# Third stage of a transformer layer's expert block: two PSUM banks per unit, one addition for both tiles, weighting by four blocks, x2 joined in the last group

**Profiler page.** The page is one execution under the profiler, slowest core; times in us unless marked ns, Lnnn a source line. Parts: engine busy times, 40 slices in busy tenths (PEclk is TensorE's granted clock), DMA queues, the critical chain, the costliest instruction groups (busy, mean ns, idle before and its releaser), DMA issues.

```text
span 4144.5 us, 68649 instructions
## 1 busy us (share of the span) xinstructions
PE 3902.2 (94%) x25123; PEld 3823.2 (92%) x25123; DVE 3103.3 (75%) x4273; ACT 1057.3 (26%) x1096; POOL 1372.6 (33%) x947
## 2 busy tenths in 40 slices
PE   7999999999999998999999999999998989999988
PEld 7889888898899998989999999999998989999988
DVE  6877877788776413477869999996788878888785
ACT  3222222232223112222233333332212222222211
POOL 3333333333334443465642222222133323323220
PEclk9999999999999998999999999999999999999999
DMA  7998989979978986876769999999688887887884
GB/s 284 315 341 307 325 291 351 335 274 345 344 247 290 345 311 227 281 263 229 249 242 387 386 377 392 381 389 385 244 333 309 310 314 292 325 312 296 322 302 150
DMA packets 451447, 1285.21 MB, mean 310 GB/s; under 512 B 34128, under 2 KB 258128, under 8 KB 343120
## 3 DMA queue, kind: packets, MB, share of 16 engines
q1 hardware_dynamic: 372336, 876.99, 59.6%
q0 software_dynamic: 46080, 335.56, 20.9%
q10 hardware_dynamic: 32832, 70.07, 4.4%
HBM read 1070.18 MB, written 345.75 MB: 342 GB/s over the span
## 4 chain that ended last, share of the span: by engine, by line
PE 45%; DVE 17%; issue 16%; DMA 11%; POOL 5%; SPq 3%; ACT 1%; DVEq 1%; POOLq 0%; ACTq 0%
PE ST L1732 17%; PE PA L1489 16%; PE ST L1822 9%; DMA w_raw<-w_all 6%; POOL w_lo L590 5%; DVE w_lo L1319 4%; DMA u_rows<-u_out 4%; DVE xg L1023 3%; DVE PA L1400 2%; PE ST L1797 2%; SPq L389 1%; DVE a_st L1360 1%; DVE u_out L926 1%; DVE acc L1386 1%; DVE wt_hi L1363 1%
## 5 line engine op out<-in xcount | busy, mean ns | idle before, releaser
L590 POOL TENSOR_TENSOR w_lo<-w_raw,w_hi 128x512 fp32r<-128x512 f32 x612 | 841.1, 1406 | 1243.4 <-ACT w_hi L645 1243.4
L645 ACT ACTIVATE w_hi<-w_raw 128x2048 fp32r<-128x2048 f32 x368 | 703.4, 1912 | 1451.7 <-PE ST L1822 634.5
L1822 PE MATMUL ST<-wt_hi,w_hi 128*128 128x384 f32 x2048 | 698.9, 341 | 77.2 <-DVE acc L1386 74.4
L1822 PE MATMUL ST<-wt_lo,w_hi 128*128 128x384 f32 x2048 | 695.4, 340 | 0.0
L1822 PE MATMUL ST<-wt_hi,w_lo 128*128 128x384 f32 x2048 | 694.6, 339 | 0.0
L1319 DVE TENSOR_TENSOR w_lo<-w_raw,w_hi 128x2048 fp32r<-128x2048 f32 x213 | 487.3, 2288 | 189.0 <-ACT w_hi L645 189.0
L618 POOL DMA_INDIRECT rows<-v_rows,v_idx x160 | 331.8, 2074 | 813.4 <-DVE PA L1400 783.2
L1489 PE MATMUL PA<-h_hi,w_hi 128*128 128x272 f32 x2496 | 546.3, 301 | 6.4 <-POOL w_lo L590 6.4
L1489 PE MATMUL PA<-h_hi,w_lo 128*128 128x272 f32 x2496 | 527.0, 293 | 0.0
L1489 PE MATMUL PA<-h_lo,w_hi 128*128 128x272 f32 x2496 | 526.4, 293 | 0.0
L1732 PE MATMUL ST<-h_hi,w_hi 128*128 128x384 f32 x1408 | 509.6, 362 | 5.9 <-DVE w_lo L1319 4.3
(11 more groups left out here) (271 smaller groups left out, 6293.2 us busy)
## 6 DMA issues: line engine op xcount, KB each, us to landing
w_raw<-w_all SPq DMA_DIRECT2D x368, 1024.0 KB
u_in<-w_all SPq DMA_DIRECT2D x128, 1024.0 KB, 8.5
u_rows<-u_out SPq DMA_DIRECT2D x512, 256.0 KB, 7.4
v_rows<-w_all SPq DMA_DIRECT2D x128, 1024.0 KB, 9.1
a_scr<-gb ACTq DMA_DIRECT2D x128, 192.0 KB
g_scr<-g_st ACTq DMA_DIRECT2D x24, 1024.0 KB, 12.0
a_st<-a_scr SPq DMA_DIRECT2D x15, 1536.0 KB, 8.4
gl_st<-g_scr SPq DMA_DIRECT2D x15, 1536.0 KB
```

The source lines that it names most:

```text
L590: ins = pool.tensor_tensor(w_lo[:, slot, cols], raw[:, slot, cols], w_hi[:, slot, cols].bitcast(F32), ALU.subtract)
L645: act.activation(w_hi[:, slot, :], raw[:, slot, :], ACT.Copy).then_inc(hi_ready, 1)
L1822: last = mm(PD[k], a, r_[b][:, c, :], start=(c == 0 and y == 0), stop=(c == GRP - 1 and y == 2))
```

**Starting point.**

| what | value |
|---|---|
| median of three runs | 4139.95 us |
| profiled execution, its span | 4146.39 us, 4144.5 us |
| mean granted TensorE clock | 0.973 |
| busy: PE, DVE, ACT, POOL | 94%, 75%, 26%, 33% of the span |
| third stage, by its first and last matmul | about 2951 to 4141 us |
| L1822, three kinds of matmuls, 2048 each | 698.9, 695.4, 694.6 us |
| L1822, waits on DVE acc L1386 | 74.4 us in 18 waits, longest 14.7 |
| L1319 split, one | 2.29 us |
| L1400 gathered row, one | 2.35 us |
| L1386 addition of one tile, one | 0.55 us |
| L1360, L1363, L1365 of `prep`, one of each | 0.55, 0.36, 0.56 us |
| ACT rounding of a unit (L645), one | 1.91 us |
| 1024 KB per weight block; a_st and gl_st 1536 KB each | |

**Computes.**

```python
def peer(h, w_pq, sub_k1, sub_k2, u_tab, v_tab):
    def blk(xb):
        # ... top-k keys give idx (token, head, 16 experts) and scores sc
        g = jax.nn.softmax(sc, axis=-1)
        ue = u_tab[idx]
        ve = v_tab[idx]
        a = jnp.einsum('td,thkd->thk', xb, ue).astype(f32)
        wgt = (g * jax.nn.gelu(a, approximate=False)).astype(xb.dtype)
        return jnp.einsum('thk,thkd->td', wgt, ve)

    x = x + merged @ p['w_out']          # x2
    h2 = rms_norm(x, p['norm2_g'])
    x = x + peer(h2, p['peer_wq'], p['peer_k1'], p['peer_k2'], p['peer_u'], p['peer_v'])
```

**Patch.** A unit's two tiles go to two PSUM banks, those of the next unit to the other two, and one addition takes both tiles. The weighting of a group is done in two halves of four blocks: multiplication on VectorE, rounding on ScalarE, subtraction on VectorE. SyncE issues `load_ag` after the load of the group's sixth unit, no longer after the eighth's. A second gathered row of a unit comes after the split. x2 is loaded two tiles at a time and added in the last group, not in the last but one; the transposition of the gathered sum and its taking back move into the last group; the outputs are stored in pairs. Clearings of `acc_g` become a first product without addition.

```diff
+        PB = [ST[:, 2:4, 0:NT], ST[:, 0:2, 0:NT]]
+        PB_end = [ST[:, 2:4, NT:NT + P], ST[:, 0:2, NT:NT + P]]
...
-            for x in (0, 2, 1, 7)[:max(c - GRP, 0)]:
+            for x in (0, 7, 1, 6)[:max(c - GRP, 0)]:
...
-            sp.wait_ge(w_prepped, GRP)
+            sp.wait_ge(w_prepped, 2)
             for s in a_stored:
                 sp.wait_ge(s, 16 * GRP + 1)
             load_ag(1)
+            def load_unit(g, n):
+                sp.wait_ge(lo_ready, g * GRP + (n + 1 + U_PV))
+                load_w(g * (GRP // 2) + (U_PV // 2 + 1 + n // 2), n % 2)
+
             for n in range(GRP):
-                sp.wait_ge(lo_ready, n + 1 + U_PV)
-                load_w(U_PV // 2 + 1 + n // 2, n % 2)
-            for s in a_stored:
-                sp.wait_ge(s, 16 * NU // 2 + 1)
-            sp.wait_ge(w_prepped, 2 * GRP)
-            load_ag(2)
+                load_unit(0, n)
+                if n == 5:
+                    for s in a_stored:
+                        sp.wait_ge(s, 16 * NU // 2 + 1)
+                    sp.wait_ge(w_prepped, 4)
+                    load_ag(2)
             with sp.Fori(1, NGRP - 2) as g:
                 for n in range(GRP):
-                    sp.wait_ge(lo_ready, g * GRP + (n + 1 + U_PV))
-                    load_w(g * (GRP // 2) + (U_PV // 2 + 1 + n // 2), n % 2)
-                sp.wait_ge(w_prepped, g * GRP + 2 * GRP)
-                load_ag(g + 2)
-            sp.wait_ge(acc_b_turned, 1)
+                    load_unit(g, n)
+                    if n == 5:
+                        sp.wait_ge(w_prepped, g * 2 + 4)
+                        load_ag(g + 2)
+
+            def load_x2(n):
+                sp.dma_start(gb[:, :, :], x2_scr[2 * n:2 * n + 2, :, 0:NT].rearrange("a p n -> p a n")).then_inc(xr_loaded, 16)
+
+            def store_y(d0, d1):
+                sp.wait_ge(acc_added, 2 + (NGRP - 1) * GRP + (d1 + 1) // 2 + d1 // KD)
+                sp.dma_start(y_t[d0:d1].rearrange("a p n -> p a n"), acc[:, d0:d1, :]).then_inc(y_stored, 16)
+
+            load_x2(0)
+            sp.wait_ge(acc_b_turned, 2)
             sp.dma_start(xg_res[:, :, :], x2_scr[:, :, NT:T].rearrange("c p n -> p c n")).then_inc(xg_loaded, 16)
-            for n in range(2 * GRP - 2):
-                sp.wait_ge(lo_ready, (NGRP - 2) * GRP + n + 1 + U_PV)
-                load_w((NGRP - 2) * (GRP // 2) + U_PV // 2 + 1 + n // 2, n % 2)
-                for d in (2 * n, 2 * n + 1):
-                    if d < KD:
-                        if d >= 2:
-                            sp.wait_ge(xr_taken, d - 1)
-                        sp.dma_start(gb[:, d % 2, :], x2_scr[d, :, 0:NT]).then_inc(xr_loaded[d % 2], 16)
-            sp.wait_ge(acc_g_added, 2)
-            for d in range(KD):
-                sp.wait_ge(acc_added, 2 + (NGRP - 1) * KD + d + 1)
-                sp.dma_start(y_t[d], acc[:, d, :]).then_inc(y_stored, 16)
-            sp.wait_ge(y_stored, 16 * KD)
+            for n in range(GRP):
+                load_unit(NGRP - 2, n)
+            for n in range(GRP):
+                if n < GRP - 2:
+                    load_unit(NGRP - 1, n)
+                if n:
+                    sp.wait_ge(xr_taken, n)
+                    load_x2(n)
+                if n == 3:
+                    sp.wait_ge(acc_g_added, 2)
+                if n >= 3:
+                    store_y(2 * (n - 3), 2 * (n - 2))
+            for d0, d1 in ((10, 12), (12, 14), (14, 15), (15, 16)):
+                store_y(d0, d1)
+            sp.wait_ge(y_stored, 16 * (GRP + 1))
...
-            with act.Fori(0, NV // 2 - 1) as v:
-                for n in range(2):
-                    act.wait_ge(tile_done, v * 4 + (2 * n + 2 + 4 * NA))
-                    hi(v + (U_PV // 2 + 1), n)
+            def v_halves(g, b, more, his):
+                for n in range(his):
+                    act.wait_ge(tile_done, g * KD + (2 * n + 2 + 4 * NA))
+                    hi(g * (GRP // 2) + (U_PV // 2 + 1 + n // 2), n % 2)
+                    if more and n in (3, 4):
+                        c = slice(4 * (n - 3), 4 * (n - 2))
+                        act.wait_ge(w_multed, g * 2 + (n - 2))
+                        act.activation(wt_hi[1 - b][:, c, :], a_st[:, c, :], ACT.Copy).then_inc(w_cast, 1)
+
+            with act.Fori(0, NGRP // 2 - 1) as v:
+                for b in range(2):
+                    v_halves(v * 2 + b, b, True, GRP)
+            v_halves(NGRP - 2, 0, True, GRP)
+            v_halves(NGRP - 1, 1, False, GRP - 2)
...
-            def prep(parity, c):
-                a = a_st[:, c, :]
-                own.by(V.tensor_tensor(a.rearrange("p (b n) -> p b n", n=GB), a.rearrange("p (b n) -> p b n", n=GB),
-                                       gl_st[:, :, c, :], ALU.mult))
-                settle()
-                own.by(V.tensor_copy(wt_hi[parity][:, c, :], a))
-                settle()
-                V.tensor_tensor(wt_lo[parity][:, c, :], a, wt_hi[parity][:, c, :].bitcast(F32), ALU.subtract).then_inc(w_prepped, 1)
+            def weigh(h):
+                c = slice(4 * h, 4 * h + 4)
+                a = a_st[:, c, :].rearrange("p c (b n) -> p c b n", n=GB)
+                return V.tensor_tensor(a, a, gl_st[:, :, c, :].rearrange("p b c n -> p c b n"), ALU.mult)
+
+            def weighed_lo(parity, h):
+                c = slice(4 * h, 4 * h + 4)
+                V.tensor_tensor(wt_lo[parity][:, c, :], a_st[:, c, :], wt_hi[parity][:, c, :].bitcast(F32), ALU.subtract)\
+                    .then_inc(w_prepped, 1)
...
-            def add(q, d, k, first):
-                dve.wait_ge(tile_done, q + (2 * KD + 1))
+            def add(q, n, first, k=None):
+                d = slice(2 * n, 2 * n + 2) if k is None else slice(2 * n + k, 2 * n + k + 1)
+                part = PB[n % 2] if k is None else PB[n % 2][:, k:k + 1, :]
+                dve.wait_ge(tile_done, q * 2 + (4 * NA + (2 if k is None else k + 1)))
                 if first:
-                    V.tensor_copy(acc[:, d, 0:NT], PD[k]).then_inc(acc_added, 1)
+                    V.tensor_copy(acc[:, d, 0:NT], part).then_inc(acc_added, 1)
                 else:
-                    V.tensor_tensor(acc[:, d, 0:NT], PD[k], acc[:, d, 0:NT], ALU.add).then_inc(acc_added, 1)
-
-            def residual(d):
-
-                dve.wait_ge(xr_loaded[d % 2], 16 * (d // 2 + 1))
-                dve.wait_ge(acc_added, (NGRP - 2) * KD + (d + 3))
-                V.tensor_tensor(acc[:, d, 0:NT], gb[:, d % 2, :], acc[:, d, 0:NT], ALU.add).then_inc(xr_taken, 1)
+                    V.tensor_tensor(acc[:, d, 0:NT], part, acc[:, d, 0:NT], ALU.add).then_inc(acc_added, 1)
+
+            def residual(n):
+
+                dve.wait_ge(xr_loaded, 16 * (n + 1))
+                dve.wait_ge(acc_added, (NGRP - 2) * GRP + (n + 3))
+                V.tensor_tensor(acc[:, 2 * n:2 * n + 2, 0:NT], gb[:, :, :], acc[:, 2 * n:2 * n + 2, 0:NT], ALU.add)\
+                    .then_inc(xr_taken, 1)
 
             def gather_add(x, v):
 
@@ -1397,20 +1436,27 @@
                 dve.wait_ge(row_loaded[j % NG], v * (16 * LOOP_SLOTS // NG) + 16 * (j // NG + 1))
                 dve.wait_ge(row_taken, v * LOOP_SLOTS + j)
                 col = slot(j) if x < SB else v * LOOP_SLOTS + slot(j)
-                V.scalar_tensor_tensor(acc_g, rows[j % NG][:, :], w_g[:, bass.ds(col, 1)], acc_g, ALU.mult, ALU.add)\
-                    .then_inc(row_taken, 1)
+                if x in (0, SB):
+                    V.tensor_scalar(acc_g, rows[j % NG][:, :], w_g[:, bass.ds(col, 1)], None, ALU.mult).then_inc(row_taken, 1)
+                else:
+                    V.scalar_tensor_tensor(acc_g, rows[j % NG][:, :], w_g[:, bass.ds(col, 1)], acc_g, ALU.mult, ALU.add)\
+                        .then_inc(row_taken, 1)
...
+            def b_back(n):
+
+                dve.wait_ge(acc_b_turned, n % 2 + 1)
+                dve.wait_ge(tile_done, 3 * KD + (2 * n + 2 + 4 * NA))
+                V.tensor_copy(acc[:, 8 * (n % 2):8 * (n % 2) + 8, B0:A0].rearrange("p (a b) n -> p a b n", b=4),
+                              PB_end[n % 2].rearrange("p a (b n) -> p a b n", n=BT))
...
                 parity = g0 % 2
                 for n in range(GRP):
-                    for k in range(2):
-                        q = g * KD + (2 * n + k)
-                        dve.wait_ge(acc_added, q + 1)
-                        add(q, 2 * n + k, k, first)
-                        if k == 0 and more and 3 <= n < 7:
-                            if n == 3:
-                                dve.wait_ge(al_loaded, g * 16 + 16)
-                                dve.wait_ge(gl_loaded, g * 16 + 16)
-                            prep(1 - parity, 2 * (n - 3))
-                            prep(1 - parity, 2 * (n - 3) + 1)
+                    q = g * GRP + n
+                    dve.wait_ge(acc_added, q + 1)
+                    if last:
+                        dve.wait_ge(xr_taken, n + 1)
                     if pre and n in pre:
```

(131 more changed lines are left out.)

**Effect.** The kernel now needs 2.9% more time.

The changed kernel takes 4260.79 us (median of 4 runs, 4251.99 to 4271.42), the kernel before beside it 4140.88 us. The ratio is 1.0291, with a 95% interval of 1.0272 to 1.0310: 120 us slower. The profiled execution has a span of 4269.6 us.

What follows compares the result with a forecast made beforehand. TensorE was taken to bound the third stage. A loss of 14 us at each of 14 loads (196 us), less 125 us lost before, gave about 70 us longer, taken as 65: 4205 us, range 4110 to 4245.

Steps and rivals of the forecast that it cites:

- TensorE is what ends, and a late weight load loses 7.1 us per group: Third stage, kernel before: TensorE sets the end, 66.6 us per eight units; 73.62 us pass, 7.1 lost to one late load.
- one unit earlier: SyncE's queue: the change puts the 3 MB one unit earlier, but ahead of a weight load needed two units earlier.
- SyncE stops at the sixth unit until the weighting's last subtraction, 7.5 us after that unit's matmuls: SyncE's queue, third stage: only about 7.5 us after the sixth unit's matmuls do the 3 MB go out, then the weights.
- The weights behind land some 15 us later: Group boundary: 4.2 MB and about 1.5 MB of gathered rows, at roughly 385 GB/s, land some 15 us after issue.
- the term for the transfers: Group boundary: the 15 us landing time within the forecast's 10 us of wait per load.
- In the last two groups 33 us are lost, and the change removes them: Last two groups, before: 157.85 us for 15 units needing 124.8; x2 additions, late xg_res load and transposition's wait would go.
- 5 us taken off for transfers that might share better: Final sum: about 70 us longer was taken as 65, since transfers may share better than one behind the other.
- If the weight load overtakes the 3 MB, the time is about 4040 us: SyncE's queue: weights landing within 5 us of issue make the boundary free, winning most of 125 us; no separate chance.

**Why the prediction was right in direction and wrong in size.**

The main cause: two loads of together 3 MB (a_st and gl_st, for the group after next) are issued behind the load of the group's sixth unit, not behind the eighth's, and so stand ahead of the weights of the next group's first unit in SyncE's queue. TensorE waits for these weights about 14 us in each of 14 groups and then restarts at half clock. The changed kernel took 4260.79 us, the kernel before beside it 4140.88. With the place of the two loads put back alone and all else of the change kept, it was 4081.94 us, the kernel before beside it 4146.88. The new place alone, put into the kernel before, gave 4294.39 us in one run.

- **TensorE is what ends, and a late weight load loses 7.1 us per group.** Right. With all else of the change kept and the two loads behind the eighth unit's load again, they are issued 3.7 us earlier in a group than before (1.1 us before the seventh unit's addition, not 2.6 us after that unit's end), and the loss in the middle of the stage went to zero: 66.56 us for eight units of 8.32 us. The "one unit earlier" of the forecast holds for the order of the program, not for the time.
- **SyncE stops at the sixth unit until the weighting's last subtraction, 7.5 us after that unit's matmuls.** Right: its addition starts at 3677.31 and a_st is issued at 3684.57, 7.3 us later.
- **The weights behind land some 15 us later.** This is the step that failed: the term for the transfers was too small. In the group whose trace was read, it took 19.4 us from the issue of a_st to the rounding that starts when the weights are there (3684.57 to 3703.93). I had counted 5.7 MB at 385 GB/s; in that stretch 6.83 MB moved at a mean of 353 GB/s, since the gathers took 1.98 MB, not 1.5, and the queue's own 4.85 MB included part of the next block. So the unit was usable 30.9 us after the sixth unit's end and not 27. The wait is 14.4 us and not 10, and with 3.1 us at low clock (3.6 forecast) this group loses 17.5 us; the mean over thirteen groups is 17, not 14. That makes 14 times 17, or 238 us, and not 196. The kernel before had shown the same interval, from the issue of a_st to the rounding of the weights behind it, as 21.3 us (3896.04 to 3917.37); read from there instead of worked out from bytes and a rate, the term would not have come out at 15.
- **In the last two groups 33 us are lost, and the change removes them.** Nearly: the last eight units take 72.0 us where 66.6 are needed, and 5.4 us remain, with the copy and the transposition of the gathered sum among them. The kernel before lost 125 us in the stage by the same count; after it is 243. The difference of 118 us is close to the measured 120. The forecast of 65 also had 5 us taken off for transfers that might share better; they did not. Of the 55 us by which the forecast is short, 42 are the transfers' term, about 5 these last units and 5 the deduction.
- **If the weight load overtakes the 3 MB, the time is about 4040 us.** It did not overtake. a_st landed 8.7 us after its issue, gl_st 16.3, the weights 18.1. With 1.5 MB fewer ahead of them they landed 6.3 us sooner, and the kernel took 4187.47 us. The Trainium skill, page "DMA: Bandwidth & Descriptors", section "Queues, rings and completion order", says that each DMA engine takes descriptors of one ring in ring order, though completions need not keep it, and goes round between queues packet by packet; the trace agrees as far as it goes, by the order of these landings and by the 1.98 MB of gathers that moved meanwhile from their own queue; that the turns are packet by packet, no run here shows.

Two things are at work in the place of the loads. With SyncE stopped at the same point but only 192 KB issued there, the other 2.9 MB behind the next two weight loads, the kernel took 4138.59 us (0.9980 of before). By ratios to before (1.0291 for the change, 0.9980, and 0.9837 with the loads put back, times 4147), about 129 us of the loss are the 2.9 MB ahead of the weights and about 59 us the later issue with 192 KB ahead. The forecast had named both and priced only their sum.

The rest of the change is good for the time: without the new place of the loads it is at 0.9837 of before (0.9821 to 0.9854), 65 us faster in the same series. The traces place about 50 of the 65 us in thirteen groups, whose mean fell from 73.7 to 69.9 us, and most of the rest in the last two. In those groups the weighting ends a unit earlier in the order of the program, and the 3 MB go 3.7 us earlier; that this is what wins the 50 us is argued from the traces, not shown by a run. Nor was it run which part of the rest does how much, or why three early groups with twelve gathered rows still lose 12.5 to 13.2 us each.

**What to carry to other kernels.**

Here loads of one queue landed in the order of their issue. So ask of every large prefetch which small load stands behind it and when that one is wanted; here 3 MB that were first read 57 us after their issue delayed 1 MB that was due about 5 us after it (TensorE wanted the unit at about 3694, and rounding and split take 4.2 us). A wait that a queue's program makes for the prefetch delays everything behind it too, even when few bytes go there: with 192 KB about 5 us a group. And where the kernel before already shows the interval that is forecast, read it there. When a change bundles a good rearrangement with a moved load, time the move alone: here the sign of the result hung on the place of two loads.

**What the runs showed of the hardware.**

While 3 MB from SyncE's queue and gathers from another ran together, the DMA engines moved 353 GB/s on the mean of 19.4 us (6.83 MB), with 332 and 364 GB/s in 5 us stretches of full share, and 398 at the end of it, when the block of weights was moving. In the last stretch of 5 us before the restart the granted clock was 0.50, the lower of TensorE's two levels (1.2 of 2.4 GHz), after TensorE had stood still since about 3694; it was full again in the stretch that began 7 us after the restart. A restart after a wait of 14.4 us and one after a wait of 3.9 us (in the kernel before) cost nearly the same beyond the wait, 3.1 and 3.2 us (eight units took 84.0 and 73.6 us, and need 66.56). After a wait of 2.9 us, in the kernel that issued 192 KB behind the sixth unit's load, it was 1.9 us (71.3 us for eight units): the first matmuls still ran at full clock, and from 1 to 2 us after the restart the granted clock was at the lower level (one row of it below), which it left again some 3 us later.

```profile
3615.00:3616.00 1.00, 1.00 (x5) 1.00 (x5) 1.00 (x1) 0.00 (x0) 0.00 (x0) 0.50 1.06 376
```
